# A two-layer decoder trunk on one core: weight pieces fetched two jobs ahead in layer 1, and one selection and the value split moved behind the first attention scores

## The chip, the core and the metric

The kernel runs on one core of a Trainium2 chip. The metric is the device time of one execution in microseconds (us), as the median of several executions. The engines are called by the names of the profile: PE (matmul), DVE (vector), ACT (scalar activation), POOL (GpSimd) and SP, whose queue issues nearly all DMAs. Each engine runs its own instruction list strictly in order and meets the others only through semaphores.

## The reference, cut to what matters

Two layers over 1024 tokens of width 1024. Layer 0 is latent attention, layer 1 is sparse attention: an indexer scores all earlier keys of every query, the 256 best are kept, and grouped attention (8 query heads, 2 key/value heads) runs over these alone. The part that the change touches is layer 1 up to its first two heads:

```python
q, k, v, qi, ki, wi, z = jnp.split(h @ w_in, DSA_SPLITS, axis=-1)
q = rope(q.reshape(B, S, DSA_HEADS, DSA_HEAD_DIM), pos)
k = rope(k.reshape(B, S, DSA_KV_HEADS, DSA_HEAD_DIM), pos)
...
score = jnp.einsum('bqhk,bqh->bqk', jax.nn.relu(logits), wi * (IDX_HEADS ** -0.5))
score = jnp.where(causal[None], score, -jnp.inf)
_, idx = lax.top_k(score, top_k)
...
s = jnp.where(valid[:, :, None, None, :], s, -jnp.inf)
pr = jax.nn.softmax(s, axis=-1).astype(v.dtype)
o = jnp.einsum('bqgrk,bqkgd->bqgrd', pr, v_sel)
...
return (o * jax.nn.silu(z)) @ w_out
```

All products are in f32 accuracy. The kernel gets it by cutting every operand into a high part (rounded to the matmul's type) and a low part (the rest) and adding three products (low by high, high by low, high by high; `product`, lines 2089 to 2092).

## The kernel before

**Order of the work.** `plan()` writes one list of steps by hand. Every engine's program walks that list from front to back and emits its own share of each step, so the order of the list is the order on every engine. A step of the list carries the semaphore values it waits for.

**Weights.** A projection chunk is 512 output columns wide and has eight pieces of 128 rows (d = 0 to 7). `w()` makes a step of each: SP loads the piece into one of three landing slots (`raw`, line 1268) once the piece three before it has been split, and POOL splits it into `ring_hi` (line 1411) and `ring_lo` (line 1414). `ahead()` (line 170) puts the pieces of the next chunk among the jobs of the present one: pieces 0 and 1 before job 0, then piece t + 1 before job t. On SP the load of a piece stands behind the store of the results of an earlier job.

**Projections of layer 1.** The chunks follow one another as kv, q, q, z, z (numbers 2 to 6), eight jobs each, 24 matmuls a job. The first job of a chunk needs all eight pieces. DVE takes the result out of PSUM: it rotates q and k (lines 1713 to 1718) or multiplies z by a row of factors (line 1853), and ACT applies SiLU to z (line 1610). PSUM banks 0 to 3 (ring "A") are used in turn for the jobs, banks 4 to 7 (ring "B") for everything that is turned, and a bank must be taken out before it is used again.

**The search.** Meanwhile the 256th best score of every query is searched bit by bit, 32 rounds (steps `bit`, `bit_end`): in each, DVE counts three key tiles (line 1985) and ACT three (line 1592), and the next round's candidate needs both counts. The rounds stand between the jobs. `last_step` ends the search, and six steps `sel` (line 2031 for DVE, 1602 for ACT) mark the selected keys of query block t, in the order of SELECT = 6, 4, 7, 3, 5, 2: a compare (line 2039), a running sum (line 2040), a tiny sum (line 2042) and the mark (line 2044). These stand in `z_extra` (line 855), which is called after every z job k = 0 to 15: `last_step` and five selections at k = 8 to 13, the sixth at k = 14.

**The start of attention.** Also in `z_extra`: k = 10 and 12 turn and split the first queries and keys; k = 13 splits the first values (`v_split`: ACT copies 128x1024 to `act_hi`, line 1689, DVE takes the rest, line 2082); k = 14 issues the scores of head 0 for query blocks 6 and 7 (called S6 and S7 below, `s_step`), before the last z job (k = 15). Then the heads follow. A step S makes scores on PE, DVE adds the mask and takes them out with their extreme (line 2062); E is the exponential on ACT (line 1674) and the scaling on POOL (lines 1446 and 1447); T turns the probabilities on PE (line 2329), ACT and DVE split them (lines 1485 and 1705); PV multiplies with the values. T7, the turning of S7's probabilities, needs two banks of ring "B", and the second is the one in which the last z job was made. The values of the second group are split whole within head 1 (i = 6).

**Masks.** POOL makes the masks of all blocks from the marks (`mask`, line 1430); each waits for all selections that stand before it in the list.

## Time and profile before

| | us |
|---|---|
| median of 3 executions | 1289.53 (1289.3 to 1290.39) |
| the profiled execution, whole | 1288.91 |
| its span | 1287.0 |
| PE busy | 1267.0 (98%) |
| DVE busy | 813.2 (63%) |
| ACT busy | 595.0 (46%) |
| POOL busy | 510.1 (40%) |

Start times in all rows are counted from the start of the span, so some 1.9 us lie outside of it. A row of the timeline gives start, length, engine, source line, operation, output <- inputs, and in brackets the idle time of that engine before it with what ended it. A matmul's length overlaps the next one's start, so what PE really spends is read from start to start. The chain of work is followed back from the last instruction: at each step to what released it, or to the instruction before it on its engine.

### The profile page before, as it was taken

The page shows a single profiled execution, that of the slowest core. Times are in us where ns is not written, and L with a number is a line of the kernel's source. Part 1 is how long each engine was busy: PE and PEld are TensorE (multiplying, and loading weights), DVE is VectorE, ACT ScalarE, POOL GpSimd, SP SyncE. Part 2 cuts the span into 40 slices and gives each one's busy share as a digit, 9 for nine tenths or more (in the row PEclk, how much of TensorE's full clock was granted, in tenths as well). Part 3 has the DMA queues.
Part 4 walks back from the last instruction along what each step waited for, and adds up shares of the span by engine and source line. Part 5 has one row for each costly group of instructions (what it writes and reads, how often), then busy time and mean ns, then how long its engine had stood idle before and what let it go on. Part 6 is the DMA issues. An engine that isn't in the chain of part 4 may idle for free.

```text
span 1287.0 us, 19413 instructions
## 1 busy us (share of the span) xinstructions
PE 1267.0 (98%) x6735; PEld 1086.3 (84%) x6735; DVE 813.2 (63%) x1588; ACT 595.0 (46%) x1175; POOL 510.1 (40%) x691
## 2 busy tenths in 40 slices
PE   9999999999999999999999999999899999999997
PEld 7888889999998888888888887888789998888885
DVE  7444546555656636546888789989878776344234
ACT  8422145454444214213345566684666664124222
POOL 2541044554546632333410423232566657432201
PEclk9999999999999999999999999999999999999999
DMA  6232432121112432322321323243222212431123
GB/s 212 76 116 81 132 107 78 40 72 50 58 34 67 131 99 83 98 72 83 114 61 42 99 82 107 90 131 99 91 83 83 74 46 70 138 108 38 53 66 90
DMA packets 94655, 111.16 MB, mean 86 GB/s; under 512 B 10208, under 2 KB 56544, under 8 KB 94560
## 3 DMA queue, kind: packets, MB, share of 16 engines
q1 hardware_dynamic: 94560, 109.92, 27.8%
q8 instruction: 57, 0.93, 0.3%
q14 instruction: 38, 0.31, 0.1%
HBM read 78.96 MB, written 27.79 MB: 83 GB/s over the span
## 4 chain that ended last, share of the span: by engine, by line
PE 79%; DVE 13%; ACT 5%; issue 2%; DMA 0%; POOL 0%; DVEq 0%; POOLq 0%; SPq 0%; ACTq 0%
PE psum L2090 22%; PE psum L2092 22%; PE psum L2091 22%; PE psum L2329 5%; ACT psum L1592 4%; DVE gz L1985 3%; PE psum L2313 3%; DVE act_lo L1705 2%; PE psum L2297 2%; DVE p L1713 1%; DVE psum L1714 1%; PE psum L2155 1%; DVE cs L2040 1%; DVE bits_u L1993 1%; DVE bits_u L2001 1%
## 5 line engine op out<-in xcount | busy, mean ns | idle before, releaser
L2090 PE MATMUL psum<-act_hi,ring_lo 128*128 128x512 f32 x640 | 251.5, 393 | 1.7 <-POOL ring_lo L1414 0.7
L2092 PE MATMUL psum<-act_hi,ring_hi 128*128 128x512 f32 x640 | 249.3, 390 | 0.0
L2091 PE MATMUL psum<-act_lo,ring_hi 128*128 128x512 f32 x640 | 249.2, 389 | 0.0
L1411 POOL CAST ring_hi<-raw 128x512 fp32r<-128x512 f32 x120 | 80.2, 668 | 347.4 <-DMA raw<-in_dsa_w_in 175.7
L2090 PE MATMUL psum<-ring_hi,act_lo 128*128 128x512 f32 x432 | 169.0, 391 | 2.6 <-POOL ring_lo L1414 2.0
L2091 PE MATMUL psum<-ring_lo,act_hi 128*128 128x512 f32 x432 | 168.2, 389 | 0.0
L2092 PE MATMUL psum<-ring_hi,act_hi 128*128 128x512 f32 x432 | 168.2, 389 | 0.0
L1414 POOL TENSOR_TENSOR ring_lo<-raw,ring_hi 128x512 fp32r<-128x512 f32 x120 | 161.7, 1347 | 9.7
L1705 DVE TENSOR_TENSOR act_lo<-psum,act_hi 128x512 fp32r<-128x512 f32 (+2 forms) x228 | 125.0, 575 | 57.6 <-ACT act_hi L1485 31.2
L2090 PEld LDWEIGHTS psum<-act_hi,ring_lo 128*128 128x128 f32 x640 | 120.2, 188 | 27.6 <-DVE act_lo L1705 1.6
L2092 PEld LDWEIGHTS psum<-act_hi,ring_hi 128*128 128x128 f32 x640 | 120.1, 188 | 25.2
L2091 PEld LDWEIGHTS psum<-act_lo,ring_hi 128*128 128x128 f32 x640 | 120.3, 188 | 24.1
L1446 POOL TENSOR_TENSOR small<-small 128x1 f32<-128x1 f32 x128 | 70.2, 548 | 158.4 <-ACT p L1674 106.1
L2090 PE MATMUL psum<-act_hi,act_lo 128*128 128x256 f32 (+3 forms) x416 | 126.1, 303 | 0.6 <-DVE act_lo L1705 0.4
L1485 ACT ACTIVATE act_hi<-psum 128x512 fp32r<-128x512 f32 (+1 forms) x196 | 88.7, 491 | 79.1 <-PE psum L2329 78.4
L2091 PE MATMUL psum<-act_lo,act_hi 128*128 128x256 f32 (+3 forms) x416 | 122.9, 295 | 0.0
L2092 PE MATMUL psum<-act_hi 128*128 128x256 f32 (+3 forms) x416 | 122.6, 295 | 0.0
L1592 ACT ACTIVATE psum<-xr,bits_u 128x768 f32<-128x768 f32 (+2 forms) x96 | 97.2, 1013 | 51.2 <-DVE bits_u L2001 40.2
L2090 PEld LDWEIGHTS psum<-ring_hi,act_lo 128*128 128x128 f32 x432 | 81.1, 188 | 20.0 <-POOL ring_lo L1414 2.5
L2092 PEld LDWEIGHTS psum<-ring_hi,act_hi 128*128 128x128 f32 x432 | 81.1, 188 | 17.0
L2091 PEld LDWEIGHTS psum<-ring_lo,act_hi 128*128 128x128 f32 x432 | 81.1, 188 | 16.4
L1674 ACT ACTIVATE p<-p,small 128x896 f32<-128x896 f32 (+7 forms) x86 | 67.0, 780 | 42.3 <-DVE small L2054 31.7
(321 smaller groups left out, 2553.4 us busy)
## 6 DMA issues: line engine op xcount, KB each, us to landing
raw<-in_dsa_w_in SPq DMA_DIRECT2D x48, 256.0 KB, 3.1
gz<-z_scratch SPq DMA_DIRECT2D x16, 512.0 KB, 3.4
raw<-in_ple_w_gate SPq DMA_DIRECT2D x32, 256.0 KB, 3.2
raw<-in_mla_w_in SPq DMA_DIRECT2D x19, 256.0 KB, 3.1
xr<-in_x_t SPq DMA_DIRECT2D x16, 256.0 KB, 6.1
z_scratch<-gz SPq DMA_DIRECT2D x16, 256.0 KB, 2.0
raw<-in_mla_w_out SPq DMA_DIRECT2D x16, 256.0 KB, 3.4
p<-in_x_t SPq DMA_DIRECT2D x16, 256.0 KB, 3.0
```

Of the source, the lines that this page charges most:

```text
L1411: last = nc.gpsimd.tensor_copy(dst, src[:, c0:c0 + cols])
L1414: last = nc.gpsimd.tensor_tensor(dst, src[:, c0:c0 + cols], hi.bitcast(F32), ALU.subtract)
L1446: linked(nc.gpsimd.tensor_tensor(one_over, sm[:, n["ps"]:n["ps"] + 1], minus_one, ALU.pow))
L1485: nc.scalar.activation(dst, src, ACT.Copy).then_inc(sem["hi"], 1)
L1592: nc.scalar.activation(bank(6, (t + 1) * P), score_at(t), ACT.Sign, bias=u_cand.bitcast(F32)[:, i:i + 1], scale=-1.0, accum_out=cnt[:, i:i ...
L1674: nc.scalar.activation(rows[ps][:, 0:keys], rows[ps][:, 0:keys], ACT.Exp, bias=nb[:, ps:ps + 1], scale=-1.0, accum_out=sm[:, ps:ps + 1]).t ...
L1705: nc.vector.tensor_tensor(dst, src, hi.bitcast(F32), ALU.subtract).then_inc(sem["lo"], 1)
L1985: linked(nc.vector.tensor_scalar(gz[:, 0:(t + 1) * P], score_at(t), cand[:, i:i + 1], 0.0, ALU.is_lt, ALU.add, accum_out=cnt[:, i:i + 1]))
L2090: nc.tensor.matmul(dst, lhs(1), rhs(0), start=start, stop=False)
L2091: nc.tensor.matmul(dst, lhs(0), rhs(1), start=False, stop=False)
L2092: return nc.tensor.matmul(dst, lhs(0), rhs(0), start=False, stop=stop)
L2329: last = nc.tensor.transpose(bank(b)[:, i * P:(i + 1) * P], rows[n["ps"]][:, c:c + P], ident[:])
```

## The change

1. `ahead()` gets a lead: in the chunks q, q and z of layer 1 (numbers 3, 4, 5) three pieces stand before job 0, and then piece t + 2 before job t.
2. The fifth selection (block 5) and the split of the first values are taken from before S6 and S7 (k = 13) to behind them (k = 14), the value split first, then selection 5, then selection 2. The running sum of the last two selections goes to `gz` in place of `cs`, because `cs` now holds the scores of S7.
3. The value split becomes one step for ACT (`v_high`, all 1024 columns) and two for DVE (`v_low`, 512 columns each). In head 1 they are spread: `v_high` at i = 5, one `v_low` at i = 6, the other at i = 7.
4. A mask waits for its own selection alone, the masks of blocks 0 and 1 for none.

```diff
-    def ahead(chunk, job):
-
-        for d in ([0, 1] if job == 0 else [job + 1] if job + 1 < KD else []):
+    def ahead(chunk, job, lead=1):
+
+        for d in (range(lead + 1) if job == 0 else [job + lead] if job + lead < KD else []):
             w(chunk, d)
...
             if prefetch:
-                ahead(next_chunk(lay, i), job)
+                ahead(next_chunk(lay, i), job, 1 + lay)
...
-            ahead(next_chunk(1, i), t)
+            ahead(next_chunk(1, i), t, 2)
...
     def v_prep(g, ld, act_free):
-        s = add("v_split", {"hi": 1, "lo": 1}, g=g, ld=ld, act_free=act_free)
-        v_ready[g] = s.after["lo"]
-        return ("lo", s.after["lo"])
+        v_high(g, ld, act_free)
+        v_low(g, 0)
+        return v_low(g, 1)
+
+    def v_high(g, ld, act_free):
+        v_hi[g] = add("v_high", {"hi": 1}, g=g, ld=ld, act_free=act_free).after["hi"]
+
+    def v_low(g, half):
+        v_ready[g] = add("v_low", {"lo": 1}, g=g, half=half, hi=v_hi[g]).after["lo"]
+        return ("lo", v_ready[g])
...
-        if not bits and 8 <= k < 14 and after_bits:
+        if not bits and 8 <= k < 13 and after_bits:
             kind, incs, kw = after_bits.pop(0)
             add(kind, incs, **kw)
...
-        if k == 13:
-            first_q["next"] = t2_load("q", 1, v_prep(0, first_q["v_ld"], now["a_full"]))
...
         if k == 14:
+            scores_begin = now["a_full"]
             for qb in order[:2]:
...
-            kind, incs, kw = after_bits.pop(0)
-            add(kind, incs, **kw)
+            first_q["next"] = t2_load("q", 1, v_prep(0, first_q["v_ld"], scores_begin))
+            while after_bits:
+                kind, incs, kw = after_bits.pop(0)
+                add(kind, incs, **kw)
...
-            if i == 6 and h == 1:
-                rd = v_prep(1, ld2, act_free)
+            if i == 5 and h == 1:
+                v_high(1, ld2, act_free)
+            if i >= 6 and h == 1:
+                rd = v_low(1, i - 6)
...
                 elif k == "mask":
                     t = n["t"]
-                    pool.wait_ge(sem["found"], s.before["found"])
+                    if t >= FULL:
+                        pool.wait_ge(sem["found"], SELECT.index(t) + 1)
...
-                    eq, order = gz[:, 0:keys], (gz[:, CW:CW + keys] if t == FULL else cs[:, 0:keys])
+                    eq, order = gz[:, 0:keys], (gz if t in SELECT[-2:] else cs)[:, 0:keys]
...
-                elif k == "v_split":
-                    dve.wait_ge(sem["hi"], s.after["hi"])
-                    nc.vector.tensor_tensor(v1_all(1, n["g"]), t2[:].rearrange("p (a b) -> p a b", b=CW),
-                                            v1_all(0, n["g"]).bitcast(F32), ALU.subtract).then_inc(sem["lo"], 1)
+                elif k == "v_low":
+                    dve.wait_ge(sem["hi"], n["hi"])
+                    at = (6 + n["half"]) * S + n["g"] * CW
+                    nc.vector.tensor_tensor(act[1][:, at:at + CW], t2[:, n["half"] * CW:(n["half"] + 1) * CW],
+                                            act[0][:, at:at + CW].bitcast(F32), ALU.subtract).then_inc(sem["lo"], 1)
```

The list of DVE from the taking out of z job 5 (first row) on, before. The rows "ISA" are the taking out of S6 and S7; `act_lo<-t` is the value split, and the compares of `bits_u`, 768 and 384 wide, begin selections 5 and 2.

```order
L1853 TENSOR_TENSOR p<-psum,z_row 128x512
L2039 TENSOR_SCALAR gz<-xr,bits_u 128x768
L2040 SCALAR_TENSOR_TENSOR cs<-gz 128x768
L2042 SCALAR_TENSOR_TENSOR small<-cs,small 128x1
L2044 SCALAR_TENSOR_TENSOR xr<-cs,small,xr 128x768
L2082 TENSOR_TENSOR act_lo<-t,act_hi 128x2x512
L1853 TENSOR_TENSOR p<-psum,z_row 128x512
L2062 ISA p,small<-psum,xr 128x896
L2062 ISA small 128x1
L2062 ISA cs,small<-psum,xr 128x1024
L2062 ISA small 128x1
L2039 TENSOR_SCALAR gz<-xr,bits_u 128x384
```

The same stretch now:

```order
L1866 TENSOR_TENSOR p<-psum,z_row 128x512 x2
L2075 ISA p,small<-psum,xr 128x896
L2075 ISA small 128x1
L2075 ISA cs,small<-psum,xr 128x1024
L2075 ISA small 128x1
L2096 TENSOR_TENSOR act_lo<-t,act_hi 128x512 x2
L2052 TENSOR_SCALAR gz<-xr,bits_u 128x768
L2053 SCALAR_TENSOR_TENSOR gz<-gz 128x768
L2055 SCALAR_TENSOR_TENSOR small<-gz,small 128x1
L2057 SCALAR_TENSOR_TENSOR xr<-gz,small,xr 128x768
L2052 TENSOR_SCALAR gz<-xr,bits_u 128x384
L2053 SCALAR_TENSOR_TENSOR gz<-gz 128x384
```

The taking out of z jobs 5 and 6 (`p<-psum,z_row`) now stands together, the scores follow at once, and the value split and both selections stand between the scores and the taking out of the last z job, which comes two rows behind the last one shown.

The list of ACT over the same stretch, before: `p<-p` is SiLU of a z job, `xr,small<-xr,bits_u` ACT's share of a selection, the rows of line 1674 the exponentials, and `xr<-xr` SiLU of the last z job.

```order
L1610 ACTIVATE p<-p 128x512
L1602 ACTIVATE xr,small<-xr,bits_u 128x768
L1689 ACTIVATE act_hi<-t 128x2x512
L1610 ACTIVATE p<-p 128x512
L1674 ACT_TABLE_LOAD
L1674 ACTIVATE p,small<-p,small 128x896
L1674 ACTIVATE cs,small<-cs,small 128x1024
L1602 ACTIVATE xr,small<-xr,bits_u 128x384
L1610 ACT_TABLE_LOAD
L1610 ACTIVATE xr<-xr 128x512
```

Now:

```order
L1623 ACTIVATE p<-p 128x512 x2
L1687 ACT_TABLE_LOAD
L1687 ACTIVATE p,small<-p,small 128x896
L1687 ACTIVATE cs,small<-cs,small 128x1024
L1702 ACTIVATE act_hi<-t 128x2x512
L1615 ACTIVATE xr,small<-xr,bits_u 128x768
L1615 ACTIVATE xr,small<-xr,bits_u 128x384
L1623 ACT_TABLE_LOAD
L1623 ACTIVATE xr<-xr 128x512
```

The copy of the values (`act_hi<-t`) now stands behind both exponentials, and both shares of the selections stand behind it.

SP's list at the end of the first q chunk (`q_scratch<-p` are the stores of q jobs, `raw` the loads of pieces for the next chunks), before:

```order
L1313 DMA q_scratch<-p 128x512
L1268 DMA raw<-in_dsa_w_in 128x512
L1313 DMA q_scratch<-p 128x512 x2
L1268 DMA raw<-in_dsa_w_in 128x512 x2
L1313 DMA q_scratch<-p 128x512
```

Now:

```order
L1325 DMA q_scratch<-p 128x512
L1280 DMA raw<-in_dsa_w_in 128x512
L1325 DMA q_scratch<-p 128x512 x3
L1280 DMA raw<-in_dsa_w_in 128x512 x3
L1325 DMA q_scratch<-p 128x512
```

The last piece of a chunk is now loaded in front of the last three stores in place of the last two, and three pieces in place of two follow them.

## Rows read from the trace of the kernel before

**Rows 1.** The page: the chain that ended last, share of the span by engine.

```profile
PE 79%; DVE 13%; ACT 5%; issue 2%; DMA 0%; POOL 0%; DVEq 0%; POOLq 0%; SPq 0%; ACTq 0%
```

**Rows 2.** The chain of work from 735 to 912 us, its costliest lines.

```profile
by line: ACT psum L1592 24.0%; DVE gz L1985 20.8%; issue 7.8%; DVE p L1713 6.7%; DVE psum L1714 6.0%; DVE cs L2040 5.3%; DVE bits_u L2001 4.8%; DVE bits_u L1993 4.3%; DVE p L1717 4.1%; DVE p L1718 3.2%; DVE p L1853 2.2%; DVE gz L2019 2.0%; 
```

**Rows 3.** Timeline of PE: q job, z job, S6, S7, last z job, next score.

```profile
787.07 0.50 PE L2090 MATMUL psum<-ring_hi,act_lo 128*128 128x512 f32 x1 [2.04 <-POOL ring_lo L1414]
...
875.18 0.50 PE L2090 MATMUL psum<-act_hi,ring_lo 128*128 128x512 f32 x1 [0.74 <-POOL ring_lo L1414]
...
910.44 0.39 PE L2090 MATMUL psum<-act_hi,kpe_lo 128*128 128x512 f32 x1
...
913.61 0.47 PE L2090 MATMUL psum<-act_hi,kpe_lo 128*128 128x512 f32 x1 [1.80 <-DVE p L1853]
...
915.08 0.39 PE L2090 MATMUL psum<-act_hi,ring_lo 128*128 128x512 f32 x1
...
920.53 0.22 PE L2090 MATMUL psum<-act_hi,kpe_lo 128*128 128x128 f32 x1
```

**Rows 4.** Timeline of DVE, 906 to 920 us.

```profile
906.28 1.28 DVE L1705 TENSOR_TENSOR act_lo<-psum,act_hi 128x512 fp32r<-128x512 f32 x2
...
908.07 0.61 DVE L2039 TENSOR_SCALAR gz<-xr,bits_u 128x768 f32<-128x768 f32 x1
...
911.64 1.22 DVE L2082 TENSOR_TENSOR act_lo<-t,act_hi 128x1024 fp32r<-128x1024 f32 x1
...
915.27 1.22 DVE L2062 CUSTOM_DVE_ANT_0 cs<-psum,xr 128x1024 f32<-128x1024 f32 x1 [0.81 <-PE psum L2092]
...
916.42 0.41 DVE L2039 TENSOR_SCALAR gz<-xr,bits_u 128x384 f32<-128x384 f32 x1
916.87 0.96 DVE L2040 TENSOR_TENSOR_SCAN gz<-gz 128x384 f32<-128x384 f32 x1
...
918.49 1.25 DVE L2042 SCALAR_TENSOR_TENSOR small<-gz,small 128x1 f32<-128x1 f32 x1 [0.66 <-ACT xr L1602]
919.77 0.62 DVE L2044 SCALAR_TENSOR_TENSOR xr<-gz,small,xr 128x384 f32<-128x384 f32 x1
```

**Rows 5.** Timeline of ACT, 909 to 917 us.

```profile
909.65 1.05 ACT L1689 ACTIVATE act_hi<-t 128x1024 fp32r<-128x1024 f32 x1
...
914.14 1.28 ACT L1674 ACT_TABLE_LOAD   x1
...
916.54 1.15 ACT L1674 ACTIVATE cs<-cs,small 128x1024 f32<-128x1024 f32 x1
```

**Rows 6.** The chain of work from 918 to 930 us (start, us, what).

```profile
920.73 0.70 DVE xr L1853
...
921.45 0.63 ACT xr L1610
...
927.46 0.69 DVE head_w_lo L1705
...
928.16 0.44 PE psum L2329 x2
```

**Rows 7.** Timeline of PE in head 1.

```profile
956.75 0.47 PE L2090 MATMUL psum<-act_hi,kpe_lo 128*128 128x512 f32 x1 [0.55 <-DVE small L2062]
...
958.93 0.66 PE L2329 MATMUL psum<-ident,p 128*128 128x128 f32 x4 [0.57 <-POOL p L1447]
```

**Rows 8.** Timeline of POOL and of DVE around 902 us.

```profile
901.59 1.05 POOL L1429 TENSOR_SCALAR xr<-xr 128x1024 f32<-128x1024 f32 x1 [7.32 <-DVE xr L2044]
...
902.01 0.91 DVE L2039 TENSOR_SCALAR gz<-xr,bits_u 128x512 f32<-128x512 f32 x1
```

**Rows 9.** Windows at the program's end; after the length: PE, PEld, DVE, ACT, POOL busy, PEclk, DMA.

```profile
1280.00:1282.00 2.00, 0.00 (x0) 0.00 (x0) 1.11 (x2) 0.72 (x2) 0.00 (x0) 1.00 0.20 58
1282.00:1284.00 2.00, 0.00 (x0) 0.00 (x0) 1.11 (x2) 0.00 (x0) 0.74 (x2) 1.00 0.00 0
...
1285.00:1286.00 1.00, 0.00 (x0) 0.00 (x0) 0.00 (x0) 0.00 (x0) 0.00 (x0) 0.50 1.15 346
```

3 lines of the change are left out of this document (2 added, 1 removed).

## The prediction, made before the changed kernel ran

> **What bounds the kernel now.** I read the page's chain first: 79% of the chain that ended last lies on PE, 13% on DVE and 5% on ACT [rows 1]. So PE is the bound nearly everywhere, and the first question is where the 13% lies. I then took the chain of work over the stretch that the change touches, 735 to 912 us. There the reader is to see that the costliest lines are ACT's and DVE's counts of the search, the rotations, and the running sums of the selections, and that PE is not among the twelve [rows 2]. The search is a loop between DVE and ACT in which each round needs the last, and PE's projections run beside it, several jobs ahead of the taking out. PE looks busy there all the same, since it has work of its own; but time that PE saves there only lengthens its lead.
>
> Then PE's own waits in its timeline. Two are for weights: 2.04 us before the last product of the second q chunk's first job, and 0.74 us in the second z chunk's first job [rows 3]. The third, 1.80 us, is S7's, which waits for the taking out of z job 6 on DVE [rows 3], because selection 5 and the value split stand before it in DVE's list. In head 1 there are two more, 0.55 and 0.57 us [rows 7].
>
> Last, the chain behind 912 us: S7 on PE, the last z job on PE, its taking out at 920.73, SiLU at 921.45, and from there ACT without a gap, then DVE at 927.46, then PE at 928.16 [rows 6], where it turns to PE for good.
>
> **The change part by part.**
>
> *Weights two jobs ahead.* The piece that is late moves one job forward. A job takes PE 920.53 - 915.08 = 5.45 us [rows 3], more than the 2.04 and the 0.74, and nothing else in that queue grows: the same loads stand among the same stores, each one store earlier. Both waits go, and PE comes to S6 some 2.8 us earlier, 3.1 with the slow restart after a wait, an estimate. For the end this is worth nothing by itself, since neither wait lies on the chain [rows 2]; what covers it is the search, which ends when it ended before. It only lets S6 start when its keys are split. A queue that could suffer is SP's: three pieces stand before job 0 with three landing slots, so a fourth load can hold up a z store behind it until POOL has split the first piece. The z stores have two jobs' time before their rows are needed, so I take 0.
>
> *Selection 5 and value split behind the scores.* Now S6 and S7 no longer wait for them, but the last z job's taking out does: it stands behind everything that was moved, and T7 needs its bank. So the old path and the new one run between the same two points, the end of the k split on DVE at 906.28 + 1.28 = 907.56 [rows 4] and the end of that taking out. Before, that end is 920.73 + 0.70 = 921.43 [rows 6]. After, with 0.1 us for each handing over (an estimate):
>
> - S6 starts at 907.66. S7 takes PE 915.08 - 913.61 = 1.47 [rows 3]; S6 has seven eighths of its columns, 1.29 as an estimate, and ends at 908.95. The taking out of z jobs 5 and 6 is short (0.70 each [rows 6]) and done by then. S7 follows without a wait.
> - DVE takes S7 out 915.27 - 913.61 = 1.66 after its start [rows 3, 4], at 910.61, for 1.22, and is ready at 911.9 with the read-out.
> - ACT has its table (1.28) and S6's exponential behind it by then. S7's exponential takes 1.15, the value copy 1.05 [rows 5]: 914.1. DVE has nothing else and waits for it some 2.2 us. This is the new wait of the change: the value copy now stands behind both exponentials, and selection 5, on DVE, behind the value split.
> - The split in two halves, 1.22 in one piece [rows 4], with one more instruction: 1.25, to 915.35.
> - Selection 5 took 911.64 - 908.07 = 3.57 [rows 4]: 918.9. ACT's marks for it are ready by 915.3.
> - Selection 2: 0.41 + 0.96 + 0.62 [rows 4], and 0.16 for the tiny sum where nothing holds it, an estimate from the smaller ones: 2.15, to 921.05.
> - The taking out, 0.70: 921.75.
>
> That is 0.3 us later than 921.43. On top come DVE's stalls beside POOL. A compare of 512 keys, begun while POOL made a mask, took 0.91 and ended only after that [rows 8]; the wider one of 768 keys took 0.61 alone [rows 4], so at least 0.3 to 0.4 of it was a stall. Before, selection 2 had one such stall, 1.25 for a tiny sum [rows 4]. Now POOL scales S6 and S7 and makes masks while DVE runs both selections. I take 0.5 us, about one and a half of the compare's stalls, as that is the same POOL instruction; the bounds are 0 and 1.8 (one tiny sum at 1.25 and two compares). So the taking out ends 0.8 us later than before, between 0.3 and 2.1.
>
> The Trainium skill ("SBUF — State Buffer", section "SBUF: two separate sides") states that the pair of ports which DVE and GpSimd share is an exclusive lock, held for a whole instruction, and that the loser fully blocks. By that rule selection 5's compare would wait out the whole scaling of S6 and its tiny sum the end of S7's, some 1.0 us as an estimate, and the total below would be 0.5 us worse. The trace agrees as far as that compare goes; it shows part of an instruction's length and not all of it, so the sum keeps 0.5.
>
> From there the chain is the old one: SiLU, two copies, exponentials, copies, DVE, and PE's row of 928.16 [rows 6] comes 0.8 us later. All of PE's 2.8 + 1.8 us is then spent waiting at the second bank of T7. After 928.16 the chain is PE's, so the 0.8 stays.
>
> *Masks that wait for less.* POOL reaches the masks behind the two scalings, when the selections they need are made or far off the chain. DVE's scores for the next blocks stand behind the last taking out anyway. 0, as long as the taking out is the later one. The load of the next queries moves behind the value split (915.35 in place of 912.8) and is wanted after T7, some 8 us later: 0. A w_out piece that stood behind that load comes earlier, which can only help POOL.
>
> *Values of head 1 in steps.* The two waits in head 1, 0.55 + 0.57 = 1.12 us [rows 7], come from the 1.05 copy and the 1.22 split standing whole before the scores' taking out. The copy moves a step forward, into a time when ACT waits for PE, and the halves stand behind DVE work that is waited for. Both waits go. I take 1.4: 1.12 and some 0.3 for the slow restart after each. The bounds are 0.8 (one half is still in the way) and 1.6. Here PE is on the chain, so it counts in full.
>
> **Sum.** + 0.8 - 1.4 = -0.6 us. The profiled execution took 1288.91, 0.6 below the median; from the median of 1289.53 the forecast is **1288.9 us**. A measurement of this kernel can tell about 0.2% from no change, 2.6 us, so the forecast is "within". With both terms at their bounds: from 0.3 - 1.6 = -1.3 to 2.1 - 0.8 = +1.3, that is 1288.2 to 1290.8.
>
> **The rivals.**
>
> *PE's waits are worth what they show.* 2.04 + 0.74 + 1.80 + 1.4 = 6.0 us, 1283.5. For it: PE is 98% busy and 79% of the chain. Against: PE is not among the costliest lines of the chain right up to S7 [rows 2]. It needs the last taking out to come four or five us sooner than I find, and all of DVE's work on the way is only moved. Chance 8%.
>
> *The DVE chain gets shorter by luck.* Its stalls beside POOL depend on when POOL splits the weights, and all pieces move by a job. If two us of them went in the search, the result would be 1286.9 or below. Nothing in the rows says which way it goes. Chance 6%.
>
> *PE's clock falls while T7 waits.* The last z job ends at 908.95 + 1.47 + 5.45 = 915.9, and what stands before T7's second bank takes some 2.4 us more (an estimate), so PE stands still from about 918.3 to 922.4, 4.1 us, twice its longest wait so far (2.04). At the end of the program, where no matmul runs from 1280 on, the clock is granted in full until 1284 and is 0.50 at 1285 [rows 9], the 1.2 GHz level. If a gap of this kind is enough in the middle, the 4.3 us of PE work between T7 and 928.16, an estimate from its matmuls, take twice as long, and perhaps as much again behind it: 2.0 to 4.4 us on top of -0.6, 1290.9 to 1293.3. It decides from the point where the wait at T7 outlasts what the end of the program shows, four to five us. Against it: 4.1 is at the short side of that. Chance 7%. The Trainium skill ("TensorE: Matmul & The Clock Gate", section "What's actually happening") states that an idle tensor engine is throttled to 1.2 GHz and needs activity to be released; the trace agrees at the program's end [rows 9].
>
> *The weights are not earlier where it matters.* With three slots, the fourth load may stand until POOL has split the first, and the second z chunk's last piece may be as late as before. Then z job 6 and S6 come 0.6 us later, and so does everything on the new path: 1289.5. Chance 8%.
>
> **How the numbers follow.** The forecast has 71%. Faster by over 0.2% (below 1286.95) are the first two rivals: 14%. Slower by over 0.2% (above 1292.1) is the upper half of the clock's case and some accident that I don't see, 4% each: 8%. The rest, 78%, is within. The range takes in the forecast's bounds, the fourth rival, the low end of the clock's case, and the better part of the second rival: 1286.8 to 1291.0. Left out are the first rival and the clock's case beyond 1291, with part of the accidents, together under 20%.
>
> **What the profile would show.** Right: no wait for `ring_lo` in q and z; S7 directly behind S6 near 909; DVE idle some 2 us before the value split; PE idle some 4 us inside T7 and released by the taking out of the last z job, near 922; head 1 without its two waits. Wrong: if that taking out ends before 920, or T7 doesn't wait for it, the kernel is clearly faster; if the granted clock shows less than 1.00 behind T7, it is slower; if head 1 keeps its waits, the change is worth nothing or less.

## The result: 0.29% slower, and the profile after

The changed kernel took 1293.33 us (median of 13 executions, 1291.67 to 1295.26), the kernel before 1289.3 in the same runs (1288.81 to 1290.63). The ratio is 1.0029, 95% interval 1.0021 to 1.0036: by it the kernel is slower by 3.7 us, between 2.7 and 4.6 (the medians differ by 4.0; gains and losses below go by the ratio). The forecast of 1288.9 with its range of 1286.8 to 1291.0 is missed. The profiled execution took 1293.33, its span is 1291.5 (before 1287.0). In the listing of the changed kernel the lines named so far lie some 12 to 14 further down (L2062 is L2075, L1853 is L1866).

Four stretches hold nearly the whole change. Each is the distance of two starts on DVE in the profiled execution: the tiny instruction that opens a round's end (L1993), second round to last; the end of the k split (start plus 1.28) to the taking out of the last z job; from there to the taking out of head 0's first outputs; and from head 1's first outputs to head 2's first.

| stretch | before | after | change | in the prediction |
|---|---|---|---|---|
| search, 30 rounds | 148.95 | 150.12 | +1.2 | 0 |
| k split to last taking out | 13.17 | 16.05 | +2.9 | +0.8 |
| last taking out to head 0's outputs | 10.70 | 11.64 | +0.9 | 0 |
| head 1's outputs to head 2's | 20.18 | 19.17 | -1.0 | -1.4 |

The sum is +4.0 of the 4.5 us by which the span is longer; 0.15 was there before the search, and some 0.3 came in the rest of the program.

The chain that ended last, of the changed kernel [rows 1]: DVE's share has grown by one in a hundred, PE's has fallen by one.

```profile
PE 78%; DVE 14%; ACT 5%; issue 2%; POOL 0%; DMA 0%; DVEq 0%; POOLq 0%; SPq 0%; ACTq 0%
```

PE's waits [rows 3], timeline of PE. The q job's wait of 2.04 is gone, one for weights of 1.14 has stayed in a z job, and S7's is gone. T7 waits for its first bank's data on POOL, and then, as forecast, for the last taking out on DVE, but until 925.69 and not until 922.4.

```profile
873.35 0.50 PE L2104 MATMUL psum<-act_hi,ring_lo 128*128 128x512 f32 x1 [1.14 <-POOL ring_lo L1426]
...
918.45 0.98 PE L2343 MATMUL psum<-ident,p 128*128 128x128 f32 x7 [0.85 <-POOL p L1460]
...
922.29 0.66 PE L2343 MATMUL psum<-ident,cs 128*128 128x128 f32 x4 [2.50 <-POOL cs L1460]
...
925.69 1.11 PE L2343 MATMUL psum<-ident,cs 128*128 128x128 f32 x4 [2.74 <-DVE xr L1866]
```

Timeline of DVE [rows 4, 6], from the k split to the first outputs. DVE waits 2.26 for the value copy, as forecast. Then the two halves and three of the eight instructions of the selections are longer: the halves take 1.69 in place of the 1.25 forecast (1.22 in one piece before), selection 5's sum 2.36 (before 1.76), selection 2's compare 1.16 (0.41) and its mark 1.07 (0.62).

```profile
907.61 1.28 DVE L1718 TENSOR_TENSOR act_lo<-psum,act_hi 128x512 fp32r<-128x512 f32 x2
...
915.39 1.69 DVE L2096 TENSOR_TENSOR act_lo<-t,act_hi 128x512 fp32r<-128x512 f32 x2 [2.26 <-ACT act_hi L1702]
...
917.64 2.36 DVE L2053 TENSOR_TENSOR_SCAN gz<-gz 128x768 f32<-128x768 f32 x1
...
920.23 1.02 DVE L2057 SCALAR_TENSOR_TENSOR xr<-gz,small,xr 128x768 f32<-128x768 f32 x1
921.29 1.16 DVE L2052 TENSOR_SCALAR gz<-xr,bits_u 128x384 f32<-128x384 f32 x1
...
923.67 1.07 DVE L2057 SCALAR_TENSOR_TENSOR xr<-gz,small,xr 128x384 f32<-128x384 f32 x1
924.94 0.69 DVE L1866 TENSOR_TENSOR xr<-psum,z_row 128x512 f32<-128x512 f32 x1 [0.20 <-DVE xr L2057]
...
936.58 0.42 DVE L2088 TENSOR_TENSOR xr<-psum,gz 128x256 f32<-128x256 f32 x1 [1.92 <-PE psum L2106]
```

Timeline of POOL beside it. POOL is held up as much: its tiny instruction takes 1.98 (before 0.55), the scaling of S7's rows 1.78 (before 1.13).

```profile
914.62 1.30 POOL L1426 TENSOR_TENSOR ring_lo<-raw,ring_hi 128x512 fp32r<-128x512 f32 x1
...
916.98 1.42 POOL L1460 TENSOR_SCALAR p<-p,small 128x896 f32<-128x896 f32 x1
918.37 1.98 POOL L1459 TENSOR_TENSOR small<-small 128x1 f32<-128x1 f32 x1
...
920.46 1.78 POOL L1460 TENSOR_SCALAR cs<-cs,small 128x1024 f32<-128x1024 f32 x1
...
922.69 0.84 POOL L1451 CAST ring_hi<-tri 128x128 fp32r<-128x128 f32 x1
923.62 0.72 POOL L1453 TENSOR_SCALAR ring_hi<-xr 128x640 fp32r<-128x640 f32 x1
```

In the kernel before, the same sum, tiny instruction and scaling (timelines of DVE and of POOL):

```profile
908.72 1.76 DVE L2040 TENSOR_TENSOR_SCAN cs<-gz 128x768 f32<-128x768 f32 x1
...
921.31 0.55 POOL L1446 TENSOR_TENSOR small<-small 128x1 f32<-128x1 f32 x1
921.97 1.13 POOL L1447 TENSOR_SCALAR cs<-cs,small 128x1024 f32<-128x1024 f32 x1
```

Windows of the same stretch (columns as in [rows 9]). PE has hardly any work from 920 to 926, and the granted clock is 0.50, the 1.2 GHz level, from 924 to past 932, although PE is busy again without a gap by 930.

```profile
922.00:924.00 2.00, 0.66 (x4) 0.42 (x4) 1.89 (x4) 0.00 (x0) 1.91 (x5) 0.84 0.00 0
924.00:926.00 2.00, 0.31 (x2) 0.31 (x3) 1.64 (x4) 0.33 (x1) 0.34 (x1) 0.50 0.00 0
...
930.00:932.00 2.00, 2.00 (x8) 1.86 (x8) 1.83 (x4) 1.68 (x5) 1.74 (x4) 0.50 0.69 247
932.00:934.00 2.00, 2.00 (x11) 1.84 (x10) 1.81 (x5) 0.99 (x3) 0.71 (x2) 0.60 0.74 220
934.00:936.00 2.00, 2.00 (x19) 2.00 (x19) 0.67 (x3) 1.23 (x3) 1.80 (x3) 1.00 0.00 0
```

### The profile page after: what moved, and what is told of

Same layout as the page of the kernel before. It is cut to its first block, busy times and chain, and to the rows that moved or that the text cites. A ratio compares the mean times of both kernels' runs of the same rounds, so it can differ in the third digit from the quotient of the medians.

```text
span 1291.5 us, 19414 instructions
## 1 busy us (share of the span) xinstructions
PE 1270.3 (98%) x6735; PEld 1089.2 (84%) x6735; DVE 814.7 (63%) x1590; ACT 595.4 (46%) x1175; POOL 514.2 (40%) x691
## 4 chain that ended last, share of the span: by engine, by line
PE 78%; DVE 14%; ACT 5%; issue 2%; POOL 0%; DMA 0%; DVEq 0%; POOLq 0%; SPq 0%; ACTq 0%
PE psum L2104 22%; PE psum L2105 22%; PE psum L2106 22%; PE psum L2343 5%; ACT psum L1605 4%; DVE gz L1998 3%; PE psum L2327 3%; DVE act_lo L1718 2%; PE psum L2311 2%; DVE p L1726 1%; DVE psum L1727 1%; PE psum L2169 1%; DVE bits_u L2006 1%; DVE p L1730 1%; DVE cs L2053 1%
```

## The experiments

In all tables below "search", "way" (k split to last taking out), "behind" (to head 0's outputs) and "head 1" are the four stretches of above, read in the same manner from each kernel's profiled execution; ratios are to the kernel before on the same chip.

### The parts alone

The lead alone (edits as in the change's part 1, on the kernel before):

```diff
-    def ahead(chunk, job):
-        for d in ([0, 1] if job == 0 else [job + 1] if job + 1 < KD else []):
+    def ahead(chunk, job, lead=1):
+        for d in (range(lead + 1) if job == 0 else [job + lead] if job + lead < KD else []):
```

> Only the lead of the weight pieces. In the profile of the changed kernel the search ends 1.1 to 1.3 us later (the k split on DVE at 907.61 in place of 906.28). Theory L, the earlier splits on POOL lengthen the counts of the search on DVE: the k split again comes 1.0 to 1.3 us later and, with the old order behind it, the whole kernel is 0.9 to 1.3 us slower, 1290.2 to 1290.6. Rival, the search's end moved for another reason and the lead is worth nothing, as predicted: k split within 0.3 us of 906.28 and 1289.0 to 1289.6. Second rival, the two PE waits count: faster by 1 us or more.

Values in steps and masks alone (the change's parts 3 and 4); in the first group both halves stand where the whole split stood. One thing more moved with this edit: on SP the load of a w_out piece came ahead of the load of the next queries:

```diff
+        if k in (9, 11, 13):
+            w(chunk_of(1, 7), k // 2 - 4)
         if k == 13:
             first_q["next"] = t2_load("q", 1, v_prep(0, first_q["v_ld"], now["a_full"]))
-        if k in (9, 11, 13):
-            w(chunk_of(1, 7), k // 2 - 4)
```

> Only the values in steps (both groups; for the first group both halves where the whole split stood) and the masks that wait for less. Predicted term -1.4, bounds -0.8 to -1.6: 1287.7 to 1288.5, with head 1's waits of 0.55 and 0.57 gone. Rival, the steps only move the waits: 1289.0 to 1289.6, and new waits of about 0.5 us in the same head.

The reorder alone (part 2 of the change, halves of the value split together in head 1):

```diff
-        if not bits and 8 <= k < 14 and after_bits:
+        if not bits and 8 <= k < 13 and after_bits:
...
+            first_q["next"] = t2_load("q", 1, v_prep(0, first_q["v_ld"], scores_begin))
+            while after_bits:
```

> Only selection 5 and the first value split behind the first scores, weights one job ahead as before, head 1's values whole as before. Theory S, DVE and POOL hold each other up behind the scores: the taking out of the last z job ends 2.3 to 3.2 us later than 921.4, PE waits 4 to 7 us in T7, the clock then falls to 0.50 for some us, and the kernel is 3.0 to 4.2 us slower, 1292.3 to 1293.5. Rival, the prediction's sum was right for this part and the loss came with the lead: taking out 0.3 to 1.5 us later, clock 1.00, 1289.6 to 1290.8.

The changed kernel with the reorder undone (the diff above backwards; SP's w_out piece comes earlier here too):

> The changed kernel with the old order at the first scores (selection 5 and value split before them), lead and head 1's steps kept. Theories L and S together: + 1.1 for the longer search, - 1.2 for head 1, so 1289.0 to 1289.6, no difference. If the lead costs nothing: 1287.8 to 1288.5, faster by 1 us or more. If the loss of the changed kernel has nothing to do with the order: 1292 to 1293.5.

| kernel | ratio (95%) | search | way | behind | head 1 |
|---|---|---|---|---|---|
| lead alone | 1.0026 (1.0017 to 1.0035) | 151.07 | 14.57 | 10.60 | 20.21 |
| values in steps alone | 0.9998 (0.9989 to 1.0007) | 148.38 | 15.23 | 10.59 | 19.16 |
| reorder alone | 1.0033 (1.0021 to 1.0046) | 147.32 | 17.97 | 10.59 | 20.26 |
| all but the reorder | 1.0025 (1.0017 to 1.0034) | 150.77 | 16.18 | 10.59 | 19.17 |

The lead, forecast at nothing, costs 3.4 us (1.0026 on 1288.8), more than theory L's 0.9 to 1.3. Two things show. The search is longer, and DVE's rows tell why: timeline of DVE and of POOL of the lead alone, around 757 us:

```profile
757.00 0.46 DVE L1993 TENSOR_TENSOR bits_u<-small 128x6 uint32<-128x6 f32 x1
757.49 0.52 DVE L2001 SCALAR_TENSOR_TENSOR bits_u<-bits_u 128x6 uint32<-128x6 uint32 x1
...
760.42 0.91 DVE L1989 TENSOR_SCALAR bits_u<-bits_u 128x6 uint32<-128x6 uint32 x1
```

```profile
756.15 1.29 POOL L1414 TENSOR_TENSOR ring_lo<-raw,ring_hi 128x512 fp32r<-128x512 f32 x1
757.38 0.61 POOL L1411 CAST ring_hi<-raw 128x512 fp32r<-128x512 f32 x1
...
760.01 1.30 POOL L1414 TENSOR_TENSOR ring_lo<-raw,ring_hi 128x512 fp32r<-128x512 f32 x1
```

These three instructions of 6 columns take 0.16 to 0.17 where nothing holds them. The first ends at 757.46 and POOL's row at 757.44, the second at 758.01 and 757.99, the third at 761.33 and 761.31: each is held to the end of the POOL instruction that it met. And such instructions are links of the search's loop.

A count over all traces tells how much of the search this is. The stretch holds 89 instructions on 6 columns. In each of the 13 kernels with whole splits 18 to 24 of them take more than 0.2 us, and 268 of these 271 end within 0.03 us of the end of a POOL instruction. What the 89 take beyond 0.16 or 0.17 each, their excess, is 8.6 us in the kernel before, 10.7 with the lead alone and 10.2 in the changed kernel. The search less its excess is 139.3 to 140.8 in all twenty kernels of this document: no two of them differ by more than 1.5 us through anything else, the loads and PE's earlier jobs included.

The other is the clock. PE gets its work earlier, so it waits longer before S7. Timeline of PE and windows of the lead alone: behind a wait of 4.48 the clock is 0.50.

```profile
917.13 0.76 PE L2090 MATMUL psum<-act_hi,kpe_lo 128*128 128x512 f32 x1 [4.48 <-DVE p L1853]
```

```profile
913.00:914.00 1.00, 0.00 (x0) 0.00 (x0) 1.00 (x1) 1.00 (x3) 0.00 (x0) 1.00 0.68 262
...
917.00:918.00 1.00, 0.87 (x2) 0.80 (x3) 1.00 (x2) 0.96 (x2) 0.00 (x0) 0.50 0.26 78
...
920.00:921.00 1.00, 1.00 (x6) 0.80 (x5) 0.93 (x1) 0.10 (x2) 0.00 (x0) 0.91 0.91 347
```

The last z job runs at half clock in part, and the way is 1.4 longer (14.57 for 13.17). The values in steps show the same on a smaller scale: POOL's split of the w_out piece now stood beside the value split (1.70 for 1.22), S7 waited half a us longer, and after this wait of 2.28 the clock was 0.50 for some three us. The way is 2.1 longer (15.23 for 13.17), which takes the 1.0 us won in head 1 and more. So the time is the rival's, no difference, but head 1's waits are gone and the loss lies elsewhere. Timeline of PE and windows of that run:

```profile
913.37 0.47 PE L2103 MATMUL psum<-act_hi,kpe_lo 128*128 128x512 f32 x1 [2.28 <-DVE p L1865]
```

```profile
914.00:915.00 1.00, 1.00 (x5) 0.81 (x4) 0.23 (x2) 1.00 (x1) 0.00 (x0) 0.68 0.89 263
...
916.00:917.00 1.00, 1.00 (x4) 0.73 (x3) 1.00 (x3) 0.60 (x3) 0.58 (x1) 0.50 0.23 86
```

The reorder alone costs 4.3 us, where theory S forecast 3.0 to 4.2, but not by its reasons alone. The clock, 0.50 from 925 to 931, cost nothing behind the last taking out (10.59). Without the lead PE is later too: DVE has nothing to do until PE has made z job 6, since selection 5 no longer fills that time, and has it all to do behind S7. Timeline of DVE:

```profile
910.23 0.69 DVE L1864 TENSOR_TENSOR p<-psum,z_row 128x512 f32<-128x512 f32 x1 [2.68 <-PE psum L2104]
```

All but the reorder was to make no difference and costs 3.2 us. That is the time of its last case, in which the order has no part in the loss, but not the reason: the old order has its own loss, for S7 waits 4.97, the clock is 0.50 from 916 to 922, and the way is 3.0 longer (16.18). Timeline of PE:

```profile
916.85 0.77 PE L2103 MATMUL psum<-act_hi,kpe_lo 128*128 128x512 f32 x1 [4.97 <-DVE p L1865]
```

The parts do not add up (3.4 - 0.3 + 4.3 = 7.4, measured 3.7): the reorder takes away the wait at S7 where the lead loses its 1.4, and the lead takes away the wait for z job 6, by which the reorder's way is longer than the changed kernel's (17.97 for 16.05). In the profiles of the lead alone, the reorder alone and all but the reorder, 0.9 to 1.3 us of the lateness is there at 500 us already, before any of these edits has an effect; the four stretches leave that out.

### PE kept busy through the waits

```diff
+            def keep_busy(b, count):
+                for _ in range(count):
+                    nc.tensor.matmul(bank(b).rearrange("p (i c) -> p i c", c=P), ones_r[:],
+                                     ones_r[:].unsqueeze(1).to_broadcast([P, 4, P]), start=True, stop=True)
...
+                    if lay == 1 and n["first"] and qb == 7:
+                        bank_free(last_z)
+                        keep_busy(last_z.banks[0], 18)
                     bank_free(s)
```

> The lead alone, and 18 matmuls of ones into the last z job's bank just before S7's wait (they add work that is thrown away, some 3.9 us at full clock, in a wait that lasted 4.48). The lead alone was 3.3 us slower. Theory of two parts, stalls of DVE in the search 2.0 to 2.8 and the clock at S7 1.2 to 1.6: the clock stays at 1.00 until the last z job is done, its taking out starts 14.5 us less 1.4 after the k split, and the kernel is 1.2 to 2.4 us slower than before. Rival, stalls alone: still 2.8 to 3.6 slower. Rival, clock alone: within 0.6 of before.

In the changed kernel the same stands ahead of T7's wait for POOL, with 24 matmuls into T7's first bank:

> The changed kernel with 24 matmuls of ones into T7's first bank before T7 (work that is thrown away, some 5.1 us, in which PE was idle). Theory: the clock stays at 1.00 through 920 to 940, the last z job's taking out ends as late as in the changed kernel (4.2 later than before), and only the 0.9 to 1.1 us that the outputs of head 0 lost behind it (5.15 in place of 4.09 later) come back: 0.6 to 1.2 us faster than the changed kernel, 2.4 to 3.2 slower than before. Rival, the clock is most of the loss: 2.5 us or more come back.

The kernel with values in steps, with SP's list as before, and the same with 7 matmuls before S7:

> Head 1's values in steps and the masks that wait for less, with SP's list of the first values exactly as before: in the run with these parts alone the w_out piece had come before the load of the next queries, POOL's split of it stood beside the value split (1.70 in place of 1.22), S7 waited 2.28 and the granted clock was 0.50 from 914 to 917. Theory: without that collision the first values cost what they cost before, S7 waits 1.8 to 1.9, the clock stays at 1.00, and head 1's gain of 1.0 us (the step at the output of head 1 in four profiles) shows at the end: 0.7 to 1.3 us faster than before. Rival, the halves of the first split are the loss: again no difference, S7 waits over 2.2.

> The run with head 1's steps in the old order (weights one ahead), and 7 matmuls of ones (1.7 us, thrown away) into the last z job's bank before S7's wait of 1.87. Theory: that wait is near the point where the clock falls, and in part of its executions (mean granted clock 0.995 to 0.997) it did; with PE kept busy none falls, and head 1's 1.0 us shows in full: 0.8 to 1.6 us faster than before. Rival, the spread of the executions has nothing to do with the clock: 0.0 to 0.7 faster, as without the matmuls.

| kernel | ratio (95%) | search | way | behind | head 1 |
|---|---|---|---|---|---|
| lead, PE busy | 1.0011 (1.0002 to 1.0020) | 150.66 | 13.11 | 10.59 | 20.18 |
| changed, PE busy | 1.0025 (1.0015 to 1.0034) | 148.49 | 16.04 | 10.59 | 19.16 |
| values in steps, SP as before | 0.9997 (0.9988 to 1.0006) | 149.22 | 13.23 | 10.63 | 19.16 |
| the same, PE busy | 0.9996 (0.9987 to 1.0005) | 148.55 | 13.16 | 10.62 | 19.17 |

With PE busy the lead's way is that of before (13.11), and 2.0 of its 3.4 us are back: the theory of two parts, the clock being 1.4 to 2.0 and the search the rest. In the changed kernel the way stays (16.04) and only the stretch behind falls back from 11.64 to 10.59: the clock was 1.0 us of the loss there, and the rival that it was most of it falls. This rests on the profiles: the ratio (1.0025 for 1.0029) can't tell 1.0 us from none, and the profiled execution is the fastest of nine (1290.56, their median 1292.16). The two runs with values in steps are too near to before to tell 0.4 from 1.0; their profiles have head 1's 1.0 us in full, S7's wait of 1.87 with the clock at 1.00 is as before, and filling it changed nothing that can be measured, as the rival had it.

### DVE beside POOL

POOL's scaling of S6's and S7's rows left out of the changed kernel:

```diff
+                    if s in first_e:
+                        nc.gpsimd.tensor_tensor(one_over, sm[:, n["ps"]:n["ps"] + 1], minus_one, ALU.pow).then_inc(sem["pn"], 1)
+                        continue
                     linked(nc.gpsimd.tensor_tensor(one_over, sm[:, n["ps"]:n["ps"] + 1], minus_one, ALU.pow))
```

> The changed kernel with POOL's scaling of S6's and S7's rows left out (head 0 only; the two tiny ops before them stay). In the changed kernel the way from the k split to the start of the last taking out is 16.05 us, of which DVE's instructions are stretched by 2.2 to 2.9 beside POOL (compare 1.16 in place of 0.41, scan 2.36 in place of 1.76, mark 1.07 in place of 0.62, split halves 1.69 in place of 1.25). Theory, these are stalls beside the two scalings: with them gone the way is 13.9 to 15.0 us and the kernel 0.8 to 2.0 us faster than the changed one (1291.3 to 1292.5 where that has 1293.3). Rival, the stretch comes from the longer DVE list itself or from ACT: 15.7 us or more, and no difference to the changed kernel.

On the lead with PE busy, POOL's splits shortened to a quarter for three chunks:

```diff
+                        cols = P if n["src"] == "dsa_in" and n["c0"] in (CW, 2120, 2632) else n["cols"]
-                        pairs = [[(w_at(part, n["buf"], n["d"], 0, n["cols"]), 0, n["cols"])] for part in range(2)]
+                        pairs = [[(w_at(part, n["buf"], n["d"], 0, cols), 0, cols)] for part in range(2)]
```

> The lead with PE kept busy at S7, and POOL splits only 128 of the 512 columns of every piece of the second q chunk and of both z chunks (the rest of these weights is left out; PE multiplies what stood there). With the lead, the search from its second to its last round took 150.2 us on the mean of five profiles, without it 148.6. Theory, DVE waits for POOL's splits during the search: with splits a third as long the search takes 147.5 us or less, and the kernel is no slower than before (within 0.6 or faster). Rival, the search is longer by the loads or by PE's earlier jobs: 149.7 or more, and still 1 to 2 us slower than before.

The same splits cut into four instructions each, nothing left out, on the changed kernel; first for all pieces of layer 1's input projection but the narrow chunk's (condition `n["cols"] == CW` in place of the one shown), then for the three chunks that are split during the search:

```diff
-                        pairs = [[(w_at(part, n["buf"], n["d"], 0, n["cols"]), 0, n["cols"])] for part in range(2)]
+                        step = P if n["src"] == "dsa_in" and n["c0"] in (CW, 2120, 2632) else n["cols"]
+                        pairs = [[(w_at(part, n["buf"], n["d"], c, step), c, step) for c in range(0, n["cols"], step)] for part in range(2)]
```

> The changed kernel, and every split of a layer-1 weight piece on POOL cut into four instructions of 128 columns for the high part and four for the low part (same bytes; 0.29 and 0.46 us each by the run with short splits, so some 3.0 us a piece in place of 1.9). Theory, DVE is held to the end of the one POOL instruction it meets: a stall is at most 0.46 in place of 1.30, DVE's excess in the search falls from 13.3 to 8 to 10.5, the search from its second to its last round takes 145 to 148 in place of 150.4, and the kernel is 1.5 to 4 us faster than the changed one. Rival, POOL's total work counts: the search takes 150 or more, and the time is that of the changed kernel or worse.

> The changed kernel with the splits cut into instructions of 128 columns only for the pieces of the second q chunk and of both z chunks. Theory: the search from its second to its last round takes 145.8 to 147.5 in place of 150.4 on the mean, the way from the k split to the last taking out stays at 15.5 to 16.5, and the kernel is 2 to 4 us faster than the changed one: within 1.5 us of before. Rival, the shorter search is spent in a longer wait elsewhere before the heads: less than 1 us faster than the changed kernel.

| kernel | ratio (95%) | search | way | behind | head 1 |
|---|---|---|---|---|---|
| changed, no scaling | 1.0025 (1.0015 to 1.0034) | 151.30 | 14.67 | 10.57 | 19.16 |
| lead, PE busy, short splits | 0.9988 (0.9979 to 0.9997) | 142.78 | 16.88 | 10.58 | 20.16 |
| changed, all splits cut | 1.0072 (1.0060 to 1.0085) | 146.48 | 18.51 | 11.15 | 19.16 |
| changed, cut in the search | 1.0007 (0.9998 to 1.0016) | 147.41 | 16.42 | 11.20 | 19.16 |

Without the scalings the way is 1.4 shorter, as the theory of the stalls has it: the sum, selection 2's compare and its mark take 1.76, 0.42 and 0.62 again. The halves still take 1.64, since they stand beside POOL's split of a w_out piece and not beside a scaling, and selection 5's mark now takes 1.47. Timeline of DVE:

```profile
916.61 1.64 DVE L2101 TENSOR_TENSOR act_lo<-t,act_hi 128x512 fp32r<-128x512 f32 x2 [2.26 <-ACT act_hi L1707]
...
918.82 1.76 DVE L2058 TENSOR_TENSOR_SCAN gz<-gz 128x768 f32<-128x768 f32 x1
...
920.80 1.47 DVE L2062 SCALAR_TENSOR_TENSOR xr<-gz,small,xr 128x768 f32<-128x768 f32 x1
922.30 0.42 DVE L2057 TENSOR_SCALAR gz<-xr,bits_u 128x384 f32<-128x384 f32 x1
...
923.95 0.62 DVE L2062 SCALAR_TENSOR_TENSOR xr<-gz,small,xr 128x384 f32<-128x384 f32 x1
```

The end gained less than it should have (1.0025 for 1.0029, which the intervals don't tell apart); this profile has the longest search of all, with an excess of 12.0. With short splits the search loses 8 us, far more than the lead ever cost, and the excess is 1.9: the stalls beside POOL are a large part of the search in every version with whole splits (7.3 to 12.0 by the count above), and the lead only changed which of them fall on its loop. (The way of 16.88 there is PE's: the 18 matmuls of ones now stand in a path that has become PE's.) With cut splits DVE is held for less, though POOL works longer, 1.01 and 1.72 for the four and four instructions in place of 0.61 and 1.30; the excess is 6.0, against 10.2 in the changed kernel by this count (the expectation had 13.3). Timeline of DVE and of POOL with all splits cut:

```profile
772.04 0.36 DVE L2003 TENSOR_SCALAR bits_u<-bits_u 128x6 uint32<-128x6 uint32 x1
```

```profile
771.07 1.72 POOL L1427 TENSOR_TENSOR ring_lo<-raw,ring_hi 128x128 fp32r<-128x128 f32 x4
772.74 1.01 POOL L1424 CAST ring_hi<-raw 128x128 fp32r<-128x128 f32 x4
```

So in the search it is the length of the single POOL instruction that counts, not POOL's work. The price of cutting everything was not foreseen: the second round of the search came 8.2 us later than before. From 560 us up to there PE waits 4.2 us for the splits themselves, and not at all in the changed kernel; where the rest comes from is not shown. Cut only in the search, the changed kernel is 2.8 us better (1.0007 for 1.0029), its search 3.0 shorter than the mean of the six kernels with the lead and whole splits (150.40: 150.12, 151.07, 150.77, 150.66, 148.49, 151.30). The seven with whole splits and no lead have 148.64 on the mean, so the lead costs 1.8 in the search.

### Another order, and what the lead is worth then

Selection 2 in selection 5's old place, selection 5 behind S7, the value copy behind that, and both halves behind the last z job (weights one job ahead, the change's parts 3 and 4):

```diff
-SELECT = [6, 4, 7, 3, 5, 2]
+SELECT = [6, 4, 7, 3, 2, 5]
...
             while after_bits:
                 kind, incs, kw = after_bits.pop(0)
                 add(kind, incs, **kw)
+            v_high(0, first_q["v_ld"], scores_begin)
...
+        if k == 15:
+            v_low(0, 0)
+            first_q["next"] = t2_load("q", 1, v_low(0, 1))
```

> Weights one job ahead, head 1 in steps, masks as changed; selection 2 (2.15 on DVE) where selection 5 (3.57) stood before S6 and S7, selection 5 behind S7, the value copy behind it on ACT, both value halves on DVE behind the last z job's taking out. Theory: DVE has z job 6 taken out as soon as PE has made it, S7 follows S6 without a wait, the last z job's taking out starts 1.5 to 2.2 us earlier than before, with head 1's 1.0 that makes 2.3 to 3.2 us faster than before: 1285.6 to 1286.5. Rival, the work only moves behind the taking out and DVE is late for T6 and T7: 0.5 to 1.5 faster, head 1's part alone. Rival, selection 5 beside POOL's scalings stalls by 2 us and the last taking out comes no earlier: no difference.

Then the value copy at k = 13, ahead of S6, and both halves directly behind S7:

```diff
+        if k == 13:
+            v_high(0, first_q["v_ld"], now["a_full"])
...
         if k == 14:
...
+            v_low(0, 0)
+            first_q["next"] = t2_load("q", 1, v_low(0, 1))
             while after_bits:
```

> As the run with selection 2 first, but the value copy on ACT stands ahead of S6 (k = 13, where ACT waits for DVE anyway) and both value halves on DVE directly behind S7's taking out, so that head 1's queries are loaded at about 916 and not at 921. There PE had waited 4.11 us for that load and the clock fell to 0.50. Theory: the wait for the load is gone, the clock stays at 1.00, the last taking out starts 0.4 to 1.2 us earlier than before counted from the k split (12.0 to 12.8 in place of 13.2), and with head 1's 1.0 the kernel is 1.2 to 2.2 us faster than before. Rival, POOL's scalings beside selection 5 stall DVE by 1 us more: no earlier taking out, 0.2 to 1.0 faster.

On this order the cut of all splits without and with the lead, and the cut in the search alone without and with it (the edits of above):

> The order with the value copy early and selection 2 first (weights one job ahead, 1.2 us faster than before), with the cut splits. Theory: the search of 148.6 falls to 144.5 to 147; PE, which is one job later than with the lead, then stands behind DVE at the first scores in part, and the kernel is 2 to 4 us faster than before. Rival: POOL's longer pieces come later to PE (its waits for weights grow by 1 us a chunk) and nothing is gained.

> The same with the lead of two jobs. Theory: with short stalls the lead no longer lengthens the search (within 0.7 of the run without lead), and PE's two waits for weights are gone; where DVE's chain has become short enough that PE is the bound at the first scores, the lead is worth 0 to 2.5 us: 2 to 5 us faster than before, and not slower than without the lead. Rival, the lead costs 1.5 us in the search here too: slower than without it by 1 us or more.

> The order with the value copy early and selection 2 first, weights one job ahead, the same cut. Theory: the search takes 145.8 to 147.5 in place of 148.6, PE (one job's wait behind) becomes the bound at z job 6 in part, and the kernel is 1.8 to 3.5 us faster than before (1.2 without the cut). Rival, PE's projections bound the end of the search already: no more than 1.2 faster.

> The same with the lead of two jobs. Theory: with every stall at most 0.46 us the lead costs nothing in the search, PE is 2.8 us further at the first scores and no longer the bound: 2.5 to 4.5 us faster than before, 0.5 to 1.5 faster than without the lead. Rival, the lead costs in the search what it cost in the changed kernel: slower than without the lead by 1 us or more.

| kernel | ratio (95%) | search | way | behind | head 1 |
|---|---|---|---|---|---|
| selection 2 first | 1.0012 (1.0003 to 1.0021) | 149.32 | 11.34 | 13.92 | 19.16 |
| copy early | 0.9991 (0.9982 to 1.0000) | 148.73 | 13.04 | 10.58 | 19.16 |
| copy early, all cut | 1.0042 (1.0028 to 1.0055) | 146.45 | 14.19 | 10.58 | 19.14 |
| copy early, lead, all cut | 1.0031 (1.0019 to 1.0042) | 146.07 | 13.53 | 10.58 | 19.16 |
| copy early, cut in the search | 1.0004 (0.9995 to 1.0013) | 147.84 | 14.17 | 10.58 | 19.16 |
| copy early, lead, cut in the search | 0.9966 (0.9953 to 0.9978) | 147.07 | 12.02 | 10.60 | 19.16 |

Selection 2 first is 1.5 us slower, not 2.3 to 3.2 faster. It did shorten the way by 1.8, within the forecast, and lost 3.2 behind it: the load of head 1's queries stands behind the value halves (both use `t2`), and PE waited 4.11 for it, after which the clock fell. Timeline of PE:

```profile
925.54 1.09 PE L2172 MATMUL psum<-ident,t 128*128 128x128 f32 x8 [4.11 <-DMA t<-q_scratch]
```

With the copy early that wait is gone; the kernel is 1.2 us faster than before (its interval reaches no difference), most of it head 1's, for the way is 13.04 and not the 12.0 to 12.8 expected: selection 5 stands beside POOL's scalings. All splits cut shortens the search as forecast (146.45 and 146.07), but both kernels are slower than before, where 2 to 5 us were to be gained: their second round comes 7.2 and 7.6 later. What the lead gains there, 1.4 us, lies within the intervals. The cut in the search alone brought nothing here, against the theory: POOL's pieces are done later, PE waits 3.90 for one in the second q chunk, the granted clock is 0.50 behind that wait until 795, and PE has become the bound at the search's end, as the rival had it (the last round to the end of the k split takes 33.1 us in place of 30.0). Timeline of PE and a window:

```profile
789.14 0.80 PE L2107 MATMUL psum<-ring_hi,act_lo 128*128 128x512 f32 x1 [3.90 <-POOL ring_lo L1429]
```

```profile
790.00:791.00 1.00, 1.00 (x3) 0.73 (x3) 0.96 (x3) 0.97 (x3) 0.00 (x0) 0.50 0.00 0
```

With the lead that wait is gone, and the lead, which cost 3.4 us on the kernel before, is worth 4.9 (0.9966 for 1.0004; 0.5 to 1.5 were expected). This kernel took 1285.47 us against 1289.11 (medians): by the ratio 4.4 us faster than before, between 2.8 and 6.1, and some 8 faster than the changed one. This order with the lead and whole splits was not run, so what the lead is worth here without the cut is not shown. S7's wait is 0.82, the last taking out waits for PE alone, and it starts 2.7 earlier than in [rows 6]. Timeline of PE, then of DVE:

```profile
909.53 0.48 PE L2107 MATMUL psum<-act_hi,kpe_lo 128*128 128x512 f32 x1 [0.82 <-DVE p L1869]
```

```profile
918.02 0.69 DVE L1869 TENSOR_TENSOR xr<-psum,z_row 128x512 f32<-128x512 f32 x1 [0.20 <-PE psum L2109]
```

## Why the prediction was wrong, step by step

- **Weights two jobs ahead, "worth nothing by itself": this step failed.** It looked at the queue of loads and at PE, and not at POOL's splits, which move with the loads and stand beside the search's tiny DVE instructions. Two rows of the kernel before showed such stalls and were used for the reorder alone; its trace held 8.6 us of them in the search. There the lead costs 1.8 us on the means, 1.2 in the profile of the changed kernel. That PE's earlier arrival does no harm was wrong too: on the old order it made S7's wait 4.48 and cost 1.4 to 2.0 us through the clock. In the new order it lets S6 start when its keys are split, as the prediction says; without it the way is 1.9 longer. The second rival had named the mechanism, stalls that move with the pieces, but only as a gain by luck.
- **The taking out of the last z job, + 0.8: mis-sized.** The order of events came out as written, with the wait of 2.2 for the value copy (2.26) and T7's wait for this taking out. The way is 16.05, forecast 13.99 (from 907.56 to 921.55). The stalls were taken at 0.5 between 0 and 1.8; the four stretched instructions alone hold 0.44 + 0.60 + 0.75 + 0.45 = 2.24 (halves, sum, compare, mark), outside the bounds, since the bounds counted one tiny instruction and two compares and left out the sum, the mark and the value split. Leaving POOL's scalings out took 1.4 of it away.
- **The port's rule.** In the search DVE's tiny instructions were held to the end of the POOL instruction, to 0.02 us in three rows. The Trainium skill ("SBUF — State Buffer", section "SBUF: two separate sides") has the loser of the shared ports fully blocked: in these rows the trace agrees with that rule. Around 918 both engines were stretched, and their rows read as taking turns: POOL's scaling of S6 ends at 918.40 inside DVE's sum, the sum at 920.00 inside POOL's tiny instruction (which ends 0.35 later), selection 5's mark at 921.25 inside the scaling of S7, that scaling at 922.24 inside selection 2's compare (which ends 0.21 later), and a mask's making at 924.34 inside selection 2's mark. That too fits the rule, with the loser changing, though no run tests it. Worked out by it, the prediction had 1.0 us in place of its 0.5; it named one compare and one tiny sum, and the halves, the sum, the second compare and the mark were held.
- **The clock, 7%: the rival came true, at half its price.** PE idled, the clock fell, and the time landed at the upper end of the rival's range; but the clock's part is 1.0 us (11.64 for 10.59), not 2.0 to 4.4. That PE's work behind T7 mostly waits for ACT and DVE anyway would explain it, but is only argued. The rival let the clock fall behind four to five us of idling; here it fell inside the second of two waits, 2.50 and 2.74 long, with four matmuls between them. The reorder alone had the clock at 0.50 until 931 and lost nothing behind (10.59). The time was in that range by luck, because of the two steps above.
- **Head 1, - 1.4: right, mis-sized within its bounds.** 1.0 in every kernel with the steps, 0.8 to 1.6 forecast. The some 0.3 added for a slow restart did not come; what the rows show of one is a first matmul of 0.47 behind a wait, for 0.39 [rows 3, 7].
- **Masks and queue moves, 0:** the w_out piece that comes earlier "can only help POOL" was wrong in kind: in the run with the values in steps it set POOL's split beside the value split, and the way lost more than head 1 won. In the changed kernel the 0.44 of the halves is its price: the split of that piece ends at 915.92 (914.62 + 1.30), and the halves begin at 915.39.
- **The other rivals.** PE's waits are not worth what they show, as argued. The lead's landing slots: one weight wait stayed (1.14 at 873.35, before 0.74), so the fourth rival was right about the place, but nothing on the chain came of it.

What stays open: what the stalls in the search cost in one execution varies with where the pieces happen to fall (148.49 to 151.30 with the lead and whole splits), and no run shows what sets that.

## What to carry to other kernels

When a change moves work on POOL, or on DVE, lay the two lists side by side over the stretch that bounds the time: each short DVE instruction that meets a long POOL one may last as long as that one, whatever its own size, and cutting the long ones helps where POOL has time to spare and hurts where its result is waited for. An engine that arrives earlier at a wait gains nothing and, if it is PE, may lose its clock there. A part that is worth nothing or less alone (the lead, the cut) can be worth most together, once the engine that hides it is no longer the bound.
